# Moving the normalise-and-add of a mixer tile's finished rows on VectorE, from behind the third convolution chunk to between the second and the third

### Which function is being tuned?

```python
def rms_norm(x, g):
    y = x * lax.rsqrt(jnp.mean(x * x, axis=-1, keepdims=True) + EPS)
    return y * g

def conformer_conv(a, gate, w_dw, b_dw, ln_g, ln_b):     # 384 channels
    v = a * jax.nn.sigmoid(gate)
    v = causal_dwconv(v, w_dw) + b_dw                    # 31 taps
    v = layer_norm(v, ln_g, ln_b)
    return jax.nn.silu(v)

# x is (1, 2048, 1024) float32, one layer
h = rms_norm(x, mix_pre_norm)
zp, za, zg, zb, zc, zx = split(h @ w_in)
ya = pool_mixer(zp, pool_maps, pool_scale)
yb = conformer_conv(za, zg, conf_dw_w, conf_dw_b, conf_ln_g, conf_ln_b)
yc = zb * causal_dwconv(zc * zx, sconv_w)                # 3 taps
y = concatenate([ya, yb, yc]) @ w_out
x = x + rms_norm(y, mix_post_norm)                       # the finished rows
h = rms_norm(x, xattn_pre_norm); x = x + rms_norm(cross_attention(h, mem_n, ...), xattn_post_norm)
h = rms_norm(x, ffn_pre_norm);   x = x + rms_norm(conv_ffn(h, ...), ffn_post_norm)
```

### What does the change do?

In a `MIX` tile `new_rows` is called inside `conformer`, ahead of chunk `j == 2`, and no longer behind it. `MIX_LAST`, and the Conformer call in the preparation, stay as they were.

```diff
                     if j == 1:
                         values(2)
+                    if j == 2 and p == MIX:
+                        new_rows(p, t, xh)
                     freed(p, t, item0 + 2 * j + 1)
                     sums = [cacc[:, j, :], ct[:, 0, 0:T]]
                     for k in range(TAPS):
...
                 lo_chunk(7)
                 if p == MIX:
                     conformer(p, t, CONF_SLOT, MCOLS)
-                new_rows(p, t, xh)
+                else:
+                    new_rows(p, t, xh)
                 end()
```

### Where does the old version spend its time?

How to read it: one execution, slowest core, us unless ns; L and a number is a source line. 1 busy time by engine, 2 the same in 40 slices (tenths; PEclk the granted TensorE clock), 3 DMA queues, 4 the chain that set the end, 5 groups by cost and what they waited for, 6 DMA issues and landing times.

```text
span 2832.1 us, 33905 instructions
## 1 busy us (share of the span) xinstructions
PE 2597.2 (92%) x11713; PEld 2143.7 (76%) x11713; DVE 1672.2 (59%) x2462; ACT 1035.4 (37%) x1624; POOL 1226.4 (43%) x469
## 2 busy tenths in 40 slices
PE   7978978969779989989999999899999999999997
PEld 7856766847657777777778887788877788878886
DVE  2498898998984364364642636706456246463362
ACT  4622323313234544444433343333433333333332
POOL 5565543634523334333443443344434534345342
PEclk9989989989989999999999999999999999999999
DMA  6634224342244244342532335233243323343231
GB/s 196 223 112 156 84 63 158 96 153 70 60 171 166 94 163 140 121 169 70 185 110 86 94 98 171 90 98 100 94 152 116 112 76 96 90 159 120 78 97 67
DMA packets 354500, 336.64 MB, mean 119 GB/s; under 512 B 12313, under 2 KB 278830, under 8 KB 354350
## 3 DMA queue, kind: packets, MB, share of 16 engines
q1 hardware_dynamic: 354349, 334.75, 37.0%
HBM read 300.10 MB, written 34.60 MB: 118 GB/s over the span
## 4 chain that ended last, share of the span: by engine, by line
PE 59%; issue 18%; DVE 18%; ACT 5%; DMA 0%; DVEq 0%; ACTq 0%
PE colb L1240 10%; PE colb L1242 10%; PE colb L1241 10%; PE accb L1240 9%; PE accb L1241 9%; PE accb L1242 9%; DVE arena L975 3%; PE colb L1274 2%; DVE xh L918 1%; ACT pair L531 1%; DVE small L844 1%; DVE small L842 1%; ACT junk L546 1%; DVE arena L1190 1%; DVE xh L850 1%
## 5 line engine op out<-in xcount | busy, mean ns | idle before, releaser
L502 POOL TENSOR_TENSOR pair<-raw,pair 128x1024 fp32r<-128x1024 f32 x462 | 1225.4, 2669 | 1569.7 <-ACT pair L531 1569.5
L1240 PE MATMUL colb<-hT,pair 128*128 128x512 f32 (+1 forms) x2080 | 814.2, 391 | 91.5 <-DVE arena L1039 46.1
L1241 PE MATMUL colb<-hT,pair 128*128 128x512 f32 (+1 forms) x2080 | 808.0, 388 | 0.0
L1242 PE MATMUL colb<-hT,pair 128*128 128x512 f32 (+1 forms) x2080 | 806.6, 388 | 0.0
L531 ACT ACTIVATE pair<-raw 128x1024 fp32r<-128x1024 f32 x462 | 481.4, 1052 | 411.5 <-PE accb L1242 290.3
L1240 PEld LDWEIGHTS colb<-hT,pair 128*128 128x128 f32 x2080 | 399.2, 192 | 185.9 <-issue 108.5
L1187 DVE TENSOR_SCALAR arena<-arena,par 128x512 f32<-128x512 f32 x176 | 239.0, 1398 | 447.6 <-ACT arena L774 442.2
L1240 PE MATMUL accb<-pair,act 128*128 128x512 f32 x1216 | 482.0, 396 | 3.9 <-DVE act L943 3.5
L1241 PE MATMUL accb<-pair,act 128*128 128x512 f32 x1216 | 477.2, 392 | 0.0
L1242 PE MATMUL accb<-pair,act 128*128 128x512 f32 x1216 | 476.7, 392 | 0.0
L1242 PEld LDWEIGHTS colb<-hT,pair 128*128 128x128 f32 x2080 | 398.7, 192 | 79.5
(11 more groups left out here) (119 smaller groups left out, 1946.7 us busy)
## 6 DMA issues: line engine op xcount, KB each, us to landing
raw<-in_ffn_w_up SPq DMA_DIRECT2D x176, 512.0 KB, 3.8
raw<-in_ffn_w_down SPq DMA_DIRECT2D x176, 256.0 KB, 2.9
raw<-in_w_in SPq DMA_DIRECT2D x68, 512.0 KB, 4.2
raw<-att_a SPq DMA_DIRECT2D x64, 256.0 KB, 3.1
raw<-att_b SPq DMA_DIRECT2D x64, 256.0 KB, 3.3
raw<-in_w_out SPq DMA_DIRECT2D x52, 256.0 KB, 2.9
xh<-in_x SPq DMA_DIRECT2D x4, 2048.0 KB, 10.5
xt<-in_x SPq DMA_DIRECT2D x4, 2048.0 KB, 15.5
```

The source lines that it names most:

```text
L502: nc.gpsimd.tensor_tensor(pair[:, b, 1, :], raw[:, r, :], pair[:, b, 0, :].bitcast(F32), ALU.subtract).then_inc(lo_done, 1)
L1240: nc.tensor.matmul(dst, sh, mh, start=first, stop=False)
L1241: nc.tensor.matmul(dst, sh, ml, start=False, stop=False)
L1242: return nc.tensor.matmul(dst, sl, mh, start=False, stop=last)
```

### What were the times without the change?

| what | value |
|---|---|
| time, median of 3 runs (range) | 2834.37 us (2832.47 to 2837.37) |
| span of the profiled execution | 2832.1 us |
| TensorE busy | 2597.2 us, 92% |
| VectorE busy | 1672.2 us, 59% |
| GpSimd busy | 1226.4 us, 43% |
| ScalarE busy | 1035.4 us, 37% |
| line 975, VectorE taps of the Conformer | x348, 318.9 us, mean 991 ns |
| line 1190, VectorE taps of the FFN, same operation and size | x352, 240.1 us, mean 740 ns |
| line 502, GpSimd low parts | x462, 1225.4 us, mean 2669 ns |

### What was expected?

VectorE was taken to set the pace, busy 167.67 us of a 181 us mixer tile. With no work removed, only contention of 0 to 1.5 us per tile, 0 to 4.5 us over three, was added: 2836 us, between 2829 and 2844.

### What happened to the run time?

The kernel needs nearly the same time, 0.23% more.

The changed kernel took 2841.55 us (median of 17 runs, 2837.17 to 2843.81); the kernel before, timed beside it, 2832.85 us. The ratio over all runs is 1.0023 with a 95% interval of 1.0016 to 1.0031: slower, by about 0.2% or 6.5 us (the two medians alone are 8.7 us apart).

A forecast was written before the change was run, and what follows sets the result against it.

The forecast's parts named there:

- The next tile's short convolution follows the chunk at once: End of a mixer tile on VectorE: after the swap the next tile's work still starts at about 779.8 us.
- 767.69 and 779.76: Start and end, in us, of VectorE's block that normalises and adds the rows before the change, 12.07 us long.
- The earlier store and loads free nothing that VectorE waits for: Transfers after the moved rows: starting them earlier was claimed to bring VectorE no gain; no size beyond nothing.
- I reckon 0 to 1.5 us lost per tile: Moved rows and taps beside GpSimd's instructions on VectorE: contention loss per mixer tile, 0 to 4.5 us over three.
- way to slower: Inverse square root's short instructions each held up 2.1 us, two more per tile: 12.6 us lost, 2847 us; no separate chance.
- The row of 2.57 us: VectorE instruction said to be stretched by GpSimd's work from 740.23 to 748.48, against 0.47 us for a like one.
- TensorE pays ... its delay is taken up: TensorE's wait for sums grows from 12.9 to about 25 us; of its short-convolution waits (4.2, 9.7), one vanishes, one shrinks some 7.
- within 0.2%: Whole kernel's time staying within 0.2% of before: chance 0.57, against 0.17 for faster and 0.26 for slower.

### Why was the prediction right in its range and wrong in its reasons?

**The main cause of the measured outcome** is the jump back at the end of VectorE's loop over the mixer tiles. VectorE's idle time at its two jumps rose from 2.4 to 8.8 us. With that loop written out and nothing else altered, the changed kernel took 0.9951 of the time of the kernel before (0.9937 to 0.9964), in place of 1.0023; the loop written out in the kernel before gave 0.9974 (0.9964 to 0.9983), of which most is a gain in the FFN and next to none in the mixer (0.3 us). So without the jumps the same move makes the kernel 7.0 us faster, and with them 6.5 us slower. In the stretch of the mixer alone, the move without the jumps gains 9.7 us, and the jumps cost 18.4 us in the changed kernel. That the 6.4 us by which the idle time rose are close to the 6.2 us by which the span grew is chance: the loss is the net of these two larger terms.

*"The next tile's short convolution follows the chunk at once": this step failed.* The prediction swapped two blocks of one busy engine and took their sum to stay, and the sum does stay. But the end of the tile is not like any other place: the program jumps there, and what VectorE still has queued when it jumps hides the jump. From the last completion that VectorE waits for to its first instruction behind the jump it takes 3.2 to 3.5 us. Ending in two adds that nothing waited for, the rows covered all but 1.1 to 1.25 us of it. Ending in a short add and a copy, the third chunk covers 0.8 us. A kernel before with one added wait for its last add, and no other change, showed 3.5 and 3.25 us idle and took 1.0016 of the time (1.0006 to 1.0025). The row that told of it is in the trace of the kernel before: 1.25 and 1.10 us of idle time without a releaser ("issue") at the two jumps. The prediction took both its times, 767.69 and 779.76, from the third tile, behind which the loop ends without a jump. There its step held (the copy at 789.02, the next tile's first work at 789.23).

*"The earlier store and loads free nothing that VectorE waits for": this step failed twice.* The earlier transfers (4.5 MB of store, gain and next rows, and 2 MB more of the rows to be added to) now fill the 16 DMA engines while VectorE jumps: their mean busy share is 1.02 where it was 0.13. With the transfers held back until after the jump, and the loop as it was, the idle time at the two jumps fell from 8.8 to 4.8 us. So of the 6.4 us of added idle time, 2.4 are the lost cover and 4.0 the DMA traffic; that kernel's time, 1.0014 (1.0005 to 1.0023), is not clear of the changed one's, since holding back costs elsewhere. One jump took 5.1 to 5.3 us at a share of 1.02 to 1.06 and 3.2 to 3.3 us at 0.01. At each jump one 8 KB packet of a DMA queue of the kind "instruction" passes, and with the DMA engines loaded it started 2.8 us after VectorE's last awaited tap, with them idle 1.1 us: 1.7 of the 2.0 us of lengthening are the wait of this packet. The Trainium skill, "Runtime: NRT & Kernel Launch", section "Instruction fetch mechanics", says that a sequencer fetches its program over a DMA queue of its own, and that a taken branch to a place outside the fetched window stalls until that page has come. The traces agree: the packet is there at each jump and, with the loop written out, at none of these places. That the packet comes late beside other traffic is this case's measurement, 2.8 against 1.1 us.

The earlier transfers also free something. With late transfers ScalarE waits for two matrices that come behind the store and the loads at each tile's start (4.3 to 4.5 and 6.8 us in the kernel before, 5.6 and 6.8 with its loop written out), and the low parts that GpSimd then makes meet three VectorE instructions in the latter, 2 us each, where the same kernel with early transfers has two. With the loop written out, a tile took 177.5 us with the transfers early and 180.6 with them late. With the loop written out and the moved rows' transfers held back, a tile took 180.8 us, the kernel 0.9980 of before (0.9971 to 0.9989), and the gain was gone. So the gain comes from the transfers; that it runs through ScalarE's waits and GpSimd's low parts is read from the timelines, where they come and go with it. In the changed kernel as it stands the jumps eat it: of the 18.4 us that they cost, 8.8 are the idle time itself. For the rest, VectorE stands while TensorE goes on, so that GpSimd makes two low parts back to back (4.75 us from 427.86, 4.76 us from 614.21) that hold up two instructions of the layer norm and, with a later one, three again. That last link is read from the timelines of the two tiles behind a jump, does not add up to the whole rest, and was not tested by itself.

*"I reckon 0 to 1.5 us lost per tile" by contention of the moved rows with GpSimd: right.* The rows took 20.9 us in their new place and 12.1 in the old one, but the chunk took 8.4 us less. Rows and chunk together, without the jump's idle time, cost 0.3 to 0.4 us more in each of the three tiles. So the prediction's way to slower, 12.6 us from held-up instructions of the inverse square root, did not come: four short instructions of the rows were held up by 2.0 to 2.3 us each, and the chunk behind them was freed of nearly as much. (The row of 2.57 us that the prediction put down to GpSimd's work from 740.23 on had ended by then; it ran beside the three low parts before, which ended at 738.61.) The Trainium skill, "SBUF — State Buffer", section "Who interferes with whom", states that a VectorE instruction with two SBUF inputs and a GpSimd instruction that reads SBUF lock each other out, not share. The trace agrees: an add of 128x4 took 2.20 us beside GpSimd and 0.15 us alone.

*"TensorE pays ... its delay is taken up": right.* Its wait for the sums of the third chunk grew from 12.9 to 25.4 us, and that for the next tile's short convolution shrank from 13.9 to 0.9 us.

The forecast of 2836 us within 2829 to 2844 held 2841.55 us by luck. It counted on "within 0.2%" as the likeliest case, came to its loss by contention alone, of which only about 1 us was there in all, and had neither of the two large terms, the gain by the earlier transfers and the jump that turned it into a loss.

### What carries over to other kernels?

The end of a loop's body is a place of its own. Leave there the work that is long, that the engine itself doesn't wait for, and that doesn't set off large transfers: it hides the jump, and a wait that empties the queue there exposes it. An idle stretch of a busy engine whose releaser is "issue", and which comes once per pass but not at the loop's exit, was that jump here; price it from the last completion that the engine waited for, not from the idle time alone, and test it with the loop written out: 2.4 us of idle time cost the mixer nothing in the kernel before, and 8.8 us cost 18.4 in the changed one. And where a block signals a store and loads, moving the block moves the traffic: ask who stood behind that traffic, and who now stands in it.

### What did the runs show of the hardware that was not expected?

A loop's jump on VectorE took 3.2 to 3.5 us beside idle or hardly loaded DMA engines and 5.1 to 5.3 us beside full ones, and a packet of an "instruction" DMA queue marks it in the trace. The idle time at a jump can also change with the code ahead of the loop: the FFN's loop, unaltered, showed 4.7 us at one instruction behind its two jumps in the kernels with the mixer's loop as a loop (4.5 and 5.0 in two of the experiments), and none at that instruction in the three with it written out. That the place of the code in memory is the reason was not tested. Whole kernels that differ in the code ahead of a loop are therefore better compared stretch by stretch. And a run of VectorE's two-input taps can hold GpSimd off for long: one low part that takes 2.4 us alone lasted 10.6 us beside the third chunk in the kernel before.
